# Four projection units instead of two between the S5 kernels and the second turn of the states

## The diff under test

FILL_SCAN goes from (2, 1) to (4, 1) and FILL_Y from 4 to 3. TensorE computes units 16 to 19 ahead of the second turn, unit 20 behind it, 21 to 23 behind the S5 output, and one unit instead of two is left ahead of HGRN2's end keys. Every fill unit in between is one number later. AFTER_SCAN becomes 21, so GpSimd splits two units more ahead of the S5 output's store, and the load of w_glu is queued behind two more weight loads. ScalarE takes five units instead of three ahead of the S5 output and two instead of three between its logarithm and the first exponential. A semaphore lets ScalarE write the first g unit only when VectorE has read the first phases.

```diff
--- before.py
+++ after.py
@@ -31,7 +31,7 @@
 
 
 
-FILL_SCAN, FILL_Y, FILL_LEVEL, GLU_AT, LATE = (2, 1), 4, (2, 1, 1, 1, 1, 1, 1, 0), 1, 3
+FILL_SCAN, FILL_Y, FILL_LEVEL, GLU_AT, LATE = (4, 1), 3, (2, 1, 1, 1, 1, 1, 1, 0), 1, 3
 N_COLS = 3 * G + 5 * CH + 2
 NBUF = 10
 OUT_ORDER = ((0, 0), (0, 1), (1, 0), (2, 0), (3, 0), (1, 1), (2, 1), (3, 1))
@@ -265,6 +265,7 @@
         states_taken = sem("states_taken")
         state_turned = sem("state_turned")
         scan_turned = sem("scan_turned")
+        phases_begun = sem("phases_begun")
         scan_step = sem("scan_step")
         s5_computed = sem("s5_computed")
         s5_taken = sem("s5_taken")
@@ -511,6 +512,8 @@
                     act.activation(vS[:, i:i + 2, c:c + 2 * P], bank.rearrange("p (a c) -> p a c", a=2), ACT.Copy
                                    ).then_inc(unit_taken, 1)
                 elif m < U_GA:
+                    if m == U_G:
+                        act.wait_ge(phases_begun, 1)
                     act.activation(gT[:, m - U_G], bank, ACT.Silu).then_inc(unit_taken, 1)
                 elif m < U_GB:
                     if m == U_GA:
@@ -1133,6 +1136,7 @@
             dve.wait_ge(chunk_states, 4)
             dve.tensor_copy(Ec[:, :, 0], sm(4))
             chain(dve.tensor_copy(Es[:, :, 0], sm(5)))
+            dve.engine_nop().then_inc(phases_begun, 1)
             for lv in range(DOUBLINGS):
                 n = 1 << lv
                 low, high = slice(0, n), slice(n, 2 * n)
```

## The program it belongs to

```python
proj = x @ w_in[l]                                 # 1024 -> 4608 columns
u_s5, q_h, f_h, i_h, g_h, gate_a, gate_b = jnp.split(proj, split_at, axis=-1)
y_a = s5_branch(u_s5, ...)                         # states by a scan, output, gelu, GLU
y_b = hgrn2_branch(q_h, f_h, i_h, g_h, ...)        # log f summed, decayed scores, state, * silu(g)
merged = sigmoid(gate_a) * (y_a @ w_pa[l]) + sigmoid(gate_b) * (y_b @ w_pb[l])
x = layer_norm(ALPHA * x + merged @ w_o[l], ...)
ffn = peer_layer(x, ...)                           # top 16 of 128 x 128 experts for 8 heads
x = layer_norm(ALPHA * x + ffn, ...)
```

## The kernel as it stood

| | |
|---|---|
| time, median of 3 | 1752.04 us (1751.96 to 1753.52) |
| the profiled execution | 1755.79 us, span 1754.0 us |
| TensorE busy | 1527.1 us (87%) |
| VectorE busy | 1184.5 us (68%) |
| ScalarE, GpSimd busy | 734.1 us (42%), 671.7 us (38%) |
| chain that ended last | DMA 40%, PE 39%, DVE 13%, ACT 5% |
| projection units (L699) in it | 7% |

### Its profile

The page is one execution under the profiler, slowest core; times in us unless marked ns, Lnnn a source line. Parts: engine busy times, 40 slices in busy tenths (PEclk is TensorE's granted clock), DMA queues, the critical chain, the costliest instruction groups (busy, mean ns, idle before and its releaser), DMA issues.

```text
span 1754.0 us, 15258 instructions
## 1 busy us (share of the span) xinstructions
PE 1527.1 (87%) x4632; PEld 760.8 (43%) x4632; DVE 1184.5 (68%) x2616; ACT 734.1 (42%) x1887; POOL 671.7 (38%) x576
## 2 busy tenths in 40 slices
PE   7997999999999798888879897978898888879776
PEld 5885878576433243333323342323333332324222
DVE  7897656434677767677666666766666676666664
ACT  4331554301255444444444444544444454444443
POOL 5521412000354344444444444444444444445440
PEclk9998999999999999999999999999999999999999
DMA  5423412361899999999999999999999999999995
GB/s 211 119 55 81 109 39 106 127 272 67 333 421 421 421 421 421 421 421 422 421 421 421 422 421 421 421 421 421 421 416 421 422 415 422 419 422 397 421 421 207
DMA packets 92643, 591.23 MB, mean 337 GB/s; under 512 B 13696, under 2 KB 13824, under 8 KB 25728
## 3 DMA queue, kind: packets, MB, share of 16 engines
q0 software_dynamic: 75088, 541.10, 75.0%
q1 hardware_dynamic: 17184, 48.05, 7.9%
q10 hardware_dynamic: 288, 1.11, 0.2%
HBM read 584.85 MB, written 4.19 MB: 336 GB/s over the span
## 4 chain that ended last, share of the span: by engine, by line
DMA 40%; PE 39%; DVE 13%; ACT 5%; issue 2%; POOL 1%; SPq 0%; DVEq 0%; POOLq 0%
DMA arena<-in_peer_uv,idxU 39%; PE PS L951 18%; PE PS L699 7%; DVE arena L1013 5%; PE PS L921 5%; DVE arena L1427 4%; PE PS L896 3%; PE PS L884 2%; PE PS L827 1%; ACT arena L641 1%; PE PS L788 1%; ACT arena L637 1%; ACT L635 1%; PE PS L807 1%; ACT L628 1%
## 5 line engine op out<-in xcount | busy, mean ns | idle before, releaser
L951 PE MATMUL PS<-arena 128*128 128x512 f32 x2048 | 987.6, 617 | 187.6 <-ACT arena L641 185.7
L1427 DVE CUSTOM_DVE_ANT_0 arena<-arena 128x1024 f32<-128x1024 f32 x512 | 626.4, 1224 | 405.4 <-DMA arena<-in_peer_uv,idxU 405.4
L454 POOL DMA_INDIRECT arena<-in_peer_uv,idxU x512 | 565.3, 1104 | 843.2 <-PE PS L951 677.1
L951 PEld LDWEIGHTS PS<-arena 128*128 128x128 f32 x2048 | 367.6, 192 | 772.8 <-ACT arena L641 439.0
L635 ACT ACTIVATE arena<-acts 128x1 f32<-128x1 f32 x512 | 103.5, 202 | 649.2 <-DVE acts L1427 648.1
L1013 DVE TENSOR_TENSOR arena<-arena 128x256 f32<-128x256 f32 (+6 forms) x232 | 198.7, 871 | 43.8 <-ACT arena L573 33.9
L641 ACT ACTIVATE arena<-sq,arena 128x128 f32<-128x128 f32 x512 | 205.5, 401 | 16.7
L637 ACT ACTIVATE arena<-arena,gates 128x1 f32<-128x1 f32 x512 | 150.9, 295 | 16.6
L419 POOL TENSOR_TENSOR w_lo<-w_in_s,w_hi 128x1024 fp32r<-128x1024 f32 x33 | 83.7, 2537 | 171.4 <-ACT w_hi L527 171.2
L921 PE MATMUL PS<-arena 128*128 128x512 f32 x256 | 119.9, 592 | 0.5 <-DMA arena<-in_w_pq 0.5
L699 PE MATMUL PS<-x_hi,w_lo 128*128 128x512 f32 x256 | 104.6, 408 | 12.5 <-DVE x_lo L1013 10.8
(11 more groups left out here) (188 smaller groups left out, 1076.6 us busy)
## 6 DMA issues: line engine op xcount, KB each, us to landing
w_in_s<-in_w_units SPq DMA_DIRECT2D x36, 512.0 KB, 3.5
arena<-in_w_pq SPq DMA_DIRECT2D x8, 1024.0 KB, 16.8
arena<-in_peer_uv,idxU POOLq DMA_INDIRECT x512, 20.0
arena<-in_w_o SPq DMA_DIRECT2D x2, 2048.0 KB, 15.0
arena<-in_xT SPq DMA_DIRECT2D x4, 512.0 KB, 8.9
arena<-in_w_pa SPq DMA_DIRECT2D x1, 2048.0 KB, 8.3
arena<-in_w_pb SPq DMA_DIRECT2D x1, 2048.0 KB, 7.6
arena<-in_x SPq DMA_DIRECT2D x4, 512.0 KB, 5.3
```

What stands on the lines that cost most here:

```text
L454: pool.indirect_dma_start(uv[b].rearrange("p a d -> p (a d)"), None, peer_uv, bass.IndirectOffsetOnAxis(idxU[n % 2][:, k:k + 1], 0)).then_ ...
L951: last = pe.matmul(PS[:, 4 + 2 * (tile % 2) + e], diag[:, m % NDIAG], uv[m % NBUF][:, 1, 512 * e:512 * e + 512], start=head == 0 and k == ...
L1427: dve.tensor_tensor_reduce(uv[m % NBUF][:, 0], uv[m % NBUF][:, 0], x1[:, n // HEADS], 1.0, 0.0, ALU.mult, ALU.add, acts[n % 2][:, k:k + 1] ...
```

## Expected

VectorE was taken to bound the kernel from 138 to 156 us. Terms: 3.1 + 0.7 - 0.5 - 1.5 = 1.8 us gained, so 1752.0 - 1.8 = 1750.2 us, range 1746.5 to 1753.3 us.

## Timing with the edit

The edit hardly moved the run time (+0.31%).

| | before | after |
|---|---|---|
| time, median (8 runs each) | 1753.81 us (1751.12 to 1755.85) | 1759.00 us (1758.16 to 1760.51) |
| ratio after to before | | 1.0031, 95% interval 1.0021 to 1.0040 |
| the profiled execution | 1755.79 us, span 1754.0 us | 1760.42 us, span 1758.6 us |
| TensorE, VectorE busy | 1527.1 us, 1184.5 us | 1528.9 us, 1184.6 us |

A forecast was written before the change was run, and what follows sets the result against it.

The forecast's parts named there:

- Two more units fit ahead of the second turn of the states, and the last scans still end at 156.2 us, so nothing is delayed: Beside VectorE's scans: third and fourth units, 5.48 us each, fit TensorE's wait; S5 still ends near 179 us.
- One more split may cost 0.5 us: Among VectorE's scans: one more splitting operation of GpSimd may cost 0.5 us.
- The strongest way to slower: both extra splits hold the scans at 2.1 us each, and the clock falls in both new gaps: Scans and both TensorE gaps: 8.2 us lost against 3.1, giving 1757.1 us; slower by over 0.2% got 0.07.
- Level 0's keys come 3.1 us earlier, measured from the S5 output: Behind S5: ScalarE's first exponential begins near 194 us, VectorE's keys end at 199.6 instead of 202.65 us; gain 3.1 us.
- Ahead of HGRN2's end keys nothing is gained and the clock may cost 1.5 us: Ahead of HGRN: 5.5 us of TensorE become idle, gaining nothing; a clock fall may cost about 1.5 us in matmuls behind.
- A shorter slow stretch at the second turn gives back 0.7 us: At the state turn: a shorter slow stretch gives back about 0.7 us.

## Review

### Why the prediction was wrong

The main cause of the 0.31% is a hold between two engines. Three splits back to back, the operations in which GpSimd makes the low part of a unit's weights, took 7.38 us and fell on one group of VectorE's scans, which took 7.86 us instead of 1.58, on the chain that leads to the S5 output. The kernel before had one such hold of 2.1 us, so the change added 4.2 us, beside 5.2 us between the medians. With GpSimd's splits made to wait until the scans were done, and the units where the change puts them, the kernel took 1754.83 us beside 1754.43 for the kernel before (ratio 1.0006 instead of 1.0031). With one split left among the scans it took 1754.45 us (ratio 1.0000). And the kernel before with two GpSimd operations added there took 1757.01 us beside 1754.47 (ratio 1.0020).

The prediction was 1750.2 us, 1.8 us faster than the 1752.0 us of three runs of the kernel before, by four terms and a claim that nothing is delayed. Eight runs of the kernel before had a median of 1753.81 us, so 1.8 us of the 8.8 between forecast and result lie in that start; the rest is the sign and size of the change.

- **Two more units fit ahead of the second turn of the states, and the last scans still end at 156.2 us, so nothing is delayed.** The first half held: TensorE ran units 18 and 19 from 140 to 151 us without a gap. The second half failed, and with it the forecast. The units needed no more of VectorE, but each unit that ScalarE takes also makes it round the weights of the unit three further on, and each rounding sets off a GpSimd split. The units brought two splits into the scans.
- **One more split may cost 0.5 us.** This is the term that was mis-sized: there were two more, and they cost 4.2 us. The kernel before showed the price already, a group of eight scans that took 3.66 us instead of 1.58 with a split over it. The guess took the extra splits for spread out, so that each would mostly meet the products. They came in a row, because ScalarE stood until 148.75 us waiting for the weights of unit 20 and then did three roundings and two takes at once. In a row they leave the scans no room: each split held one scan for its whole length, so that the first three scans of the group took 2.35, 2.38 and 2.37 us and the other five about 0.26 each.
- **The strongest way to slower: both extra splits hold the scans at 2.1 us each, and the clock falls in both new gaps.** This is what happened, and it was priced at 5.1 us net, beside 5.2 measured. Its parts came out as 4.2 us at the scans, 1.1 at level 0 and 2.1 at the end keys (2 and 2 for the clock had been forecast), against a gain of 3.1; with 0.7 us more at the second turn that is 5.0 us. So the mechanism was seen and given too little weight: slower by over 0.2% got 7 in 100.
- **Level 0's keys come 3.1 us earlier, measured from the S5 output.** Right: the distance was 202.65 less 179.01 = 23.64 us before and 206.11 less 185.58 = 20.53 us after. But TensorE now stood idle for 4.2 us ahead of them (0 instructions from 202.0 to 206.2 us) and then ran level 0 at a granted clock of 0.50, 7.06 us instead of 5.38, so that 1.1 of the 3.1 us were gone again two units later.
- **Ahead of HGRN2's end keys nothing is gained and the clock may cost 1.5 us.** Right in kind: the gap grew from 0.80 to 6.2 us, the clock was at 0.51 behind it, and the stretch took 9.79 instead of 7.71 us, so 2.1 us instead of 1.5. With six spare matmuls in the gap, and the splits held off the scans, the clock stayed at 1.00 and the stretch took 7.71 us.
- **A shorter slow stretch at the second turn gives back 0.7 us.** Wrong in sign: with the hold TensorE stood idle for 5.6 and 1.6 us ahead of the last two turns, the last one took 2.08 us as before, and the unit behind it 7.17 instead of 6.46 us, so 0.7 us were lost.

The two traces are 4.8 us apart where PEER begins, and that sum holds two accidents. The kernel after was 1.6 us late before any moved unit ran, as no other trace was. And the one trace of the kernel before took 70.43 us from level 0 to the end of level 6 of HGRN2's scores, where the kernel after and the five others, two of them with the units unmoved, took 68.60 to 68.62. Without both it is 5.0 us, beside 5.2 between the medians.

The Trainium skill has the rule behind this in "SBUF — State Buffer", section "Who interferes with whom": a VectorE instruction with two inputs in SBUF contends with a GpSimd instruction that reads SBUF, and whoever issues first has the shared pair for the whole instruction while the other fully blocks. The traces of the scans agree. A scan of 64 elements took 265 ns at the median and 2376 ns at most, about the length of one split (2337 ns). With the splits held until the scans were done, they met VectorE's next operations: one with an input in PSUM took its usual 0.69 us, and two with both inputs in SBUF took 4.78 us instead of 1.29. Which engine gives way is less plain in the levels of HGRN2. Two VectorE differences and a split met there, with the split's record 0.19 us behind the first difference and 0.94 us ahead of the second in the kernel before and in the kernel after alike. In the kernel before the second difference waited (3.40 us); in the kernel after the split waited behind both (4.44 us) and the second difference took 1.23 us.

What stays open: moving the units is worth nothing even without holds. The kernel with moved units and the kernel before, both with their splits held off the scans, are level at the end keys. The gain of 3.2 us at level 0's keys had by then been used up: 2.1 us at the unit behind the second turn, which started 0.9 us later because its split had been held, and took 7.68 instead of 6.53 us, and 1.2 us at level 0 and its two units. Behind the end keys the clock takes 2.1 us more. The two kernels differ by 2.1 us in the medians and by 3.7 us in the ratios, whose intervals allow either. It also stays open when the clock falls: with the splits held, two kernels that are the same up to there took 7.68 and 5.72 us for the unit behind the second turn, one at a granted clock of 0.50 from 157 to 160 us and one at 1.00.

### What to carry to other kernels

Filling an idle engine with work also moves the work that feeds it. Follow each moved unit to its loads, roundings and splits, and ask which engines those meet: here two matmul units in a mostly idle 18 us of TensorE brought two GpSimd splits onto VectorE's chain at 2.1 us each. Where the old trace has one group of equal instructions far longer than its siblings, find what ran beside it: that is a first estimate of the price of one more. Check a difference between two traces against a third before you explain it: 1.6 and 1.8 us of this one stood in a single trace each. And a unit taken away ahead of a wait that another engine ends gives nothing back; it can cost, as here, where TensorE came out of the gap at half clock and lost 2.1 us.

### What the runs showed of the hardware

- A GpSimd split and a VectorE scan, both reading SBUF, hold each other up for a whole instruction and don't slow each other in part: a scan of 265 ns became one of 2376 ns, and three splits in a row cost a group of eight scans 6.3 us, three times 2.1. These scans are so short that nearly the whole split, 2.34 us, is lost each time.
- Which of the two gives way isn't settled by their starts: two VectorE differences that take 2.35 us together and a split of 2.34 us, met at the same distance of 0.19 us, came out as 4.54 and 3.26 us in one trace and as 2.37 and 4.44 us in another, and the same way as the second (split 4.44 or 4.46 us) in the five other traces. In the one trace with the first outcome the levels took 1.8 us longer.
- A gap of 6.2 us in TensorE was followed by 5.4 us at a granted clock of 0.51, that is at 1.2 of its 2.4 GHz for nearly all of it; with 5.3 us of spare matmuls in such a gap it stayed at 1.00. The Trainium skill, "TensorE: Matmul & The Clock Gate", section "Part 1: The HAM clock gate", lists idle as a state at 1.2 GHz; this trace agrees.
